# Twelve of sixteen products that nobody reads are left out between the router and the first gather of a hybrid decoder layer

## The chip, the cores and the metric

The kernel runs on one core of a Trainium2 chip. The metric is the device time of one execution in microseconds, from the first instruction to the last with a little around it; lower is better. Engines are named as in the profile: PE is TensorE's matrix products, PEld its weight loads (they run beside PE), DVE VectorE, ACT ScalarE, POOL GpSimd, SP the engine whose queue issues the DMA transfers.

## The reference

One decoder layer on 256 tokens of width 1024, in float32. A mixer block (gated DeltaNet, stick-breaking attention and RG-LRU, merged by gates) is followed by a layer norm; then a router picks two of sixteen experts for each token, and a second layer norm ends the layer:

```python
x = layer_norm(DEEPNORM_ALPHA * x + mix, ln1_g[l], ln1_b[l])
ffn = grouped_moe(x, w_router, b_router, moe_w1[l], moe_w3[l], moe_w2[l])
x = layer_norm(DEEPNORM_ALPHA * x + ffn, ln2_g[l], ln2_b[l])
```

with, inside the mixture of experts,

```python
scores = jax.nn.softmax((xf @ w_router).astype(jnp.float32), axis=-1)
...
h = jax.nn.silu(jnp.einsum('nd,edf->nef', xf, w1)) * jnp.einsum('nd,edf->nef', xf, w3)
y = jnp.einsum('nef,efd->nd', (h * gate[:, :, None]).astype(x.dtype), w2)
```

## The kernel before

The program is written out by hand, one instruction stream for each engine, and the streams meet only at semaphores (`wait_ge`, `then_inc`). Nothing reorders them: what stands in PE's function in the code is PE's order on the chip.

The layer has three parts in time. The mixer takes the first 290 us or so. Then comes a short passage, from the last products of the output projection (L1531, L1541) to the first products of the experts. The experts are the third part, a loop whose body runs once for this input (`n_rounds`), over eight pairs of experts (`PAIRS`).

The short passage is the one that the change touches. In it the engines hand work to each other in turn:

- PE makes the router's products for the second half of the tokens (`router_product(1)`, L1518).
- DVE turns them into scores, with one exponential by ACT (L1051), ranks them (L2082 to L2084, twice), and writes the mask of chosen experts, `mask_r` (L2091, semaphore `mask_ready`).
- PE counts tokens with four small products of the mask with a strict triangle and with ones (L1584 to L1587, semaphore `pos_psum`), into banks 5 and 6.
- DVE makes each token's place in its expert's slots of them (L2103) and the selection matrix `pick_r` of the first four experts (L2096, `pick_ready`). ACT copies the counts (L1057, `counts_ready`) and splits the normalised tokens into a high part `x1h` (L1040, `x1h_ready`); DVE makes the low part `x1l` (L2040, `x1_split`).
- PE gathers the tokens of these four experts: 32 products with `pick_r` into banks 4 to 7 (L1596), of which the last 8 wait for `x1_split` and signal `gathered`.
- ACT reads the gathered tokens out of the banks into `xgT` in eight pieces (L1069), and PE begins on the first pair's `w1` (L1629) as soon as the first two pieces are there.

Between these steps PE runs a helper, `keep_running(n, banks, stay, move)` (L1579). It issues n products of 128 x 128 by 512 into banks whose content nobody reads before it is written anew. It is called twice. The first call makes 12 products of the constants `ones_r` and `strict_r`, behind the router's products and ahead of the wait for the mask; the second makes 4 products of `x1h` into bank 7, behind the four mask products and ahead of the wait for `pick_r`. The second one waits for `x1h_ready` first.

In the expert part PE does, for each pair, the products of `w1`, `w3` and `w2` (all L1629), four transposes (L1115), and the scatter of the pair before back to tokens (L1654); on every second pair it also gathers for the next four experts (L1596). The weights of an expert matrix come in halves of 1 MB, 96 in all, into 20 places in SBUF. SP issues them (`load_half`, L528): 17 of them before the mask is known, the 18th behind `pos_psum`, the 19th behind `sums_begun`, the 20th behind `x1_split`, and each later one behind a step of the semaphore `used`, which PE raises in its expert products when it has read a half. So from the 21st on the transfers follow PE. PE waits for each half by `wait_half`, and for the very last columns by `last_loaded`.

At the end DVE and ACT do the second layer norm, while PE makes one more gather (32 products) that is not read when the loop ends, and four transfers store the result.

Of the kernel before, what the change touches and what calls it, by code (L numbers as in the profile page):

```python
# [89 lines left out]
def hybrid_layer(nc: bass.Bass, x, w_in, dn_conv_w, dn_a_log, dn_dt_bias, dn_norm_w, lru_conv_w,  # L90
# [3 lines left out]
    with ExitStack() as ctx:  # L94
# [6 lines left out]
        def flat(ap):  # L101
            names = "abcd"[:len(ap.shape) - 1]
            return ap.rearrange(f"p {' '.join(names)} -> p ({' '.join(names)})")

        def bc(ap, axis, n):

            a = ap.unsqueeze(axis)
            shape = list(a.shape)
            shape[axis] = n
            return a.broadcast_to(shape)  # L110


        def again(name, shape, off, dt=F32R):

            return nc.alloc_sbuf_tensor_at(name, shape, dt, offset=off)
# [61 lines left out]
        strict_r = again("strict_r", [P, P], negtri_at)  # L177
        ones_r = again("ones_r", [P, P], negtri_at + 4 * P)
# [66 lines left out]
        x1h, x1l = (flat(m[:]).rearrange("p (c k d) -> p c k d", c=TC, k=KD) for m in (xh, xl))  # L245
# [36 lines left out]
        def bank(b):  # L282
            return ps[:, b, :]
# [826 lines left out]
        def _(pe):  # L1110
# [464 lines left out]
            def keep_running(n, banks, stay, move):  # L1575

                for k in range(n):

                    mm(bank(banks[k % len(banks)]), stay, move, start=True, stop=True, skip_group_check=True)  # L1579

            keep_running(12, (7, 1, 2, 3), ones_r[:], bc(strict_r[:], 1, 4))
            pe.wait_ge(S["mask_ready"], 1)
            m0, m1 = mask_r[:, 0:N_EXP], mask_r[:, N_EXP:2 * N_EXP]
            mm(bank(5)[:, 0:32], strict_r[:], mask_r[:], start=True, stop=False, skip_group_check=True)  # L1584
# [1 line left out]
            mm(bank(6)[:, 0:N_EXP], ones_r[:], m0, start=True, stop=False, skip_group_check=True)  # L1586
            mm(bank(6)[:, 0:N_EXP], ones_r[:], m1, start=False, stop=True, skip_group_check=True  # L1587
               ).then_inc(S["pos_psum"], 1)
            pe.wait_ge(S["x1h_ready"], 1)
            keep_running(4, (7,), x1h[:, 0, 0, :], flat(x1h[:, 0, 0:4, :]))  # L1590

            def gather_products(q, parts, first, last_part):

                for k in range(2):
                    for c, half in parts:
                        last = mm(bank(4 + q)[:, k * SET:(k + 1) * SET], half[:, c, 2 * q + k, :],  # L1596
                                  pick_r[:, c, :], start=(first and k == 0 and (c, half) == parts[0]),
                                  stop=last_part and (c, half) == parts[-1], skip_group_check=True)
                return last
# [633 lines left out]
```

## Time and profile before

| | us |
|---|---|
| median of 3 runs | 526.6 |
| lowest and highest | 524.37, 1028.39 |
| the profiled execution, its own time | 525.28 |
| its span, first to last instruction | 523.6 |

The profile is of one execution. Its times are from the start of its span. `xN` is the number of instructions of a row. A float32 product is recorded as two matrix instructions, so a count in the profile can be twice that in the code. The column PEclk is the TensorE clock that was granted, as a share of full speed: 1.00 is 2.4 GHz, 0.50 is 1.2 GHz; in the 40 slices of the page it is a digit, 9 for 90% or more.

### The profile page before, as it was taken

The page shows a single profiled execution, that of the slowest core. Times are in us where ns is not written, and L with a number is a line of the kernel's source. Part 1 is how long each engine was busy: PE and PEld are TensorE (multiplying, and loading weights), DVE is VectorE, ACT ScalarE, POOL GpSimd, SP SyncE. Part 2 cuts the span into 40 slices and gives each one's busy share as a digit, 9 for nine tenths or more (in the row PEclk, how much of TensorE's full clock was granted, in tenths as well). Part 3 has the DMA queues.
Part 4 walks back from the last instruction along what each step waited for, and adds up shares of the span by engine and source line. Part 5 has one row for each costly group of instructions (what it writes and reads, how often), then busy time and mean ns, then how long its engine had stood idle before and what let it go on. Part 6 is the DMA issues. An engine that isn't in the chain of part 4 may idle for free.

```text
span 523.6 us, 7711 instructions
## 1 busy us (share of the span) xinstructions
PE 508.1 (97%) x3035; PEld 351.0 (67%) x3035; DVE 247.9 (47%) x435; ACT 209.9 (40%) x252; POOL 212.8 (41%) x190
## 2 busy tenths in 40 slices
PE   8999999999999999999999989999999999999995
PEld 8899989899987888777778853345434543454344
DVE  4699635648312987885975682203020311031106
ACT  4453693442554666888871380102010201020103
POOL 8387898677455897676991000000000000000001
PEclk9999999999999999999999999999999999999998
DMA  9865645634432563645999699999999999999992
GB/s 285 232 185 155 201 140 185 182 89 155 127 116 84 180 209 132 242 159 185 402 409 421 246 362 389 424 421 421 419 422 421 422 419 422 421 422 419 424 378 81
DMA packets 50342, 149.31 MB, mean 285 GB/s; under 512 B 6433, under 2 KB 22914, under 8 KB 38274
## 3 DMA queue, kind: packets, MB, share of 16 engines
q1 hardware_dynamic: 49056, 148.50, 75.2%
q10 hardware_dynamic: 1250, 0.31, 0.3%
q8 instruction: 24, 0.39, 0.3%
q14 instruction: 12, 0.10, 0.1%
HBM read 147.76 MB, written 1.05 MB: 284 GB/s over the span
## 4 chain that ended last, share of the span: by engine, by line
PE 85%; DVE 5%; ACT 4%; POOL 3%; issue 2%; DMA 1%; DVEq 0%; SPq 0%; ACTq 0%; POOLq 0%
PE ps L1629 32%; PE ps L1193 13%; PE ps L1149 11%; PE ps L1160 6%; POOL w_lo L739 3%; PE ps L1596 3%; PE ps L1115 3%; PE ps L1531 3%; PE ps L1654 3%; PE ps L1541 1%; PE ps L1354 1%; DMA ring<-in_w_in_dram 1%; PE ps L1421 1%; ACT w_hi L785 1%; PE ps L1343 1%
## 5 line engine op out<-in xcount | busy, mean ns | idle before, releaser
L739 POOL TENSOR_TENSOR w_lo<-ring,w_hi 128x512 fp32r<-128x512 f32 x136 | 180.7, 1360 | 58.8 <-ACT w_hi L785 57.9
L773 POOL TENSOR_TENSOR ring<-ring,dn 128x512 f32<-128x512 f32 x2 | 2.6, 1280 | 240.4 <-ACT ring L1105 240.3
L785 ACT ACTIVATE w_hi<-ring 128x2048 fp32r<-128x2048 f32 x35 | 67.0, 1916 | 46.8 <-PE ps L1193 16.8
L1629 PE MATMUL ps<-ring,qk 128*64 128x512 f32 x320 | 80.6, 593 | 0.0
L1149 PE MATMUL ps<-xh,w_hi 128*128 128x256 f32 x240 | 60.5, 292 | 0.0
L1149 PE MATMUL ps<-xl,w_hi 128*128 128x256 f32 x240 | 58.4, 283 | 0.0
L1629 PEld LDWEIGHTS ps<-ring,qk 128*64 128x64 f32 x320 | 25.8, 137 | 44.8 <-issue 44.6
L2159 DVE TENSOR_TENSOR yT<-yT,ps 128x512 f32<-128x512 f32 x8 | 5.5, 689 | 94.9 <-PE ps L1629 94.9
L1149 PEld LDWEIGHTS ps<-xh,w_hi 128*128 128x128 f32 x240 | 45.9, 191 | 1.5 <-issue 0.9
L1149 PEld LDWEIGHTS ps<-xl,w_hi 128*128 128x128 f32 x240 | 46.0, 192 | 0.5 <-issue 0.5
L1193 PE MATMUL ps<-w_hi,xh 128*128 128x512 f32 x112 | 45.0, 402 | 0.0
L1193 PE MATMUL ps<-w_hi,xl 128*128 128x512 f32 x112 | 43.8, 391 | 0.0
L1629 PE MATMUL ps<-ring,yT 128*64 128x512 f32 x160 | 42.6, 595 | 0.2 <-ACT yT L1080 0.2
L1629 PE MATMUL ps<-dn,qk 128*64 128x512 f32 x96 | 42.6, 593 | 0.0
L2171 DVE SCALAR_TENSOR_TENSOR y_slot_lo<-ps,small,y_slot_hi 128x512 fp32r<-128x512 f32 x16 | 12.0, 751 | 56.7 <-ACT y_slot_hi L1087 56.7
L1160 PE MATMUL ps<-xh,w_lo 128*128 128x256 f32 x256 | 34.4, 285 | 0.9 <-DVE w_lo L1738 0.9
L1087 ACT ACTIVATE y_slot_hi<-ps,small 128x512 fp32r<-128x512 f32 x16 | 11.0, 687 | 54.5 <-PE ps L1629 54.5
L1160 PEld LDWEIGHTS ps<-xh,w_lo 128*128 128x128 f32 x256 | 32.1, 192 | 1.2 <-DVE w_lo L1738 1.2
L1080 ACT ACTIVATE yT<-ps 128x512 f32<-128x512 f32 x8 | 4.8, 598 | 62.9 <-PE ps L1115 62.9
L1193 PE MATMUL ps<-w_lo,xh 128*128 128x512 f32 x112 | 29.2, 399 | 0.0
L1629 PEld LDWEIGHTS ps<-ring,yT 128*64 128x64 f32 x160 | 13.2, 137 | 22.2 <-issue 21.0
L1078 ACT ACTIVATE yT<-ps 128x512 f32<-128x512 f32 x8 | 4.8, 597 | 50.0 <-PE ps L1629 50.0
(350 smaller groups left out, 994.7 us busy)
## 6 DMA issues: line engine op xcount, KB each, us to landing
ring<-in_moe_w_dram SPq DMA_DIRECT2D x58, 1024.0 KB, 18.5
dn<-in_moe_w_dram SPq DMA_DIRECT2D x18, 1024.0 KB, 21.2
ring<-in_w_in_dram SPq DMA_DIRECT2D x17, 1024.0 KB, 6.5
ring<-in_w_merge_dram SPq DMA_DIRECT2D x12, 1024.0 KB, 5.1
tmp<-in_moe_w_dram SPq DMA_DIRECT2D x10, 1024.0 KB, 17.4
late_home<-in_moe_w_dram SPq DMA_DIRECT2D x4, 1024.0 KB, 21.0
xin<-in_moe_w_dram SPq DMA_DIRECT2D x4, 1024.0 KB, 22.6
ring<-in_w_up_dn_dram SPq DMA_DIRECT2D x2, 1024.0 KB, 6.4
```

Source lines behind the costliest of these rows:

```text
L739: last = nc.gpsimd.tensor_tensor(lo_place(n)[:, part], raw_unit(n)[:, part], hi_place(n)[:, part].bitcast(F32), ALU.subtract)
L785: nc.scalar.activation(hi_place(n), raw_unit(n), ACT.Copy).then_inc(S["hi_ready"], 1)
L1087: nc.scalar.activation(y_slot_hi[:, half * 512:(half + 1) * 512], bank(6 + half), ACT.Copy, scale=slot_gate[:, i % 2:i % 2 + 1]).then_inc( ...
L1115: return nc.tensor.transpose(dst, src, ident[0:k, 0:k])
L1149: mm(dst[j], wh[:, k, o:o + P], rhs[:, k, :], start=(k == 0 and rhs is x_hi and j % 2 == 0), stop=False, skip_group_check=True)
L1160: last = mm(dst[j], wl[:, k, o:o + P], x_hi[:, k, :], start=False, stop=(k == ks - 1), skip_group_check=True)
L1193: last = mm(bank(ROW_BANKS[r][c]), x[:, KD // 2 * second + k, c * P:(c + 1) * P], (wh if part < 2 else wl)[:, k, :], start=(part < 2 and n ...
L1531: mm(mix_part(c, n, cols_n), part[:, k, :], wh[:, k, cols_n], start=(kh == 0 and k == 0 and part is mh), stop=False, skip_group_check=True)
L1596: last = mm(bank(4 + q)[:, k * SET:(k + 1) * SET], half[:, c, 2 * q + k, :], pick_r[:, c, :], start=(first and k == 0 and (c, half) == par ...
L1629: last = mm(dst[e * SLOTS:(e + 1) * SLOTS, :], lhsT[:, half * steps + k, e * SLOTS:(e + 1) * SLOTS], w[:, k, n * 512:(n + 1) * 512], start ...
L1654: last = mm(bank(2 * c + half), pickT[:, i % 2, c * P:(c + 1) * P], part[:, half * 512:(half + 1) * 512], start=False, stop=False, skip_gr ...
L2171: stt(y_slot_lo[:, part], bank(6 + half), slot_gate[:, i % 2:i % 2 + 1], y_slot_hi[:, part].bitcast(F32), ALU.mult, ALU.subtract).then_inc ...
```

## The change

The first call of `keep_running` makes 4 products where it made 12, one into each of the four banks. The second call, with its wait for `x1h_ready`, is gone; the wait for `x1h_ready` at the count of both halves, ahead of the gather, stays. Nothing that is read changes.

```diff
-            keep_running(12, (7, 1, 2, 3), ones_r[:], bc(strict_r[:], 1, 4))
+            keep_running(4, (7, 1, 2, 3), ones_r[:], bc(strict_r[:], 1, 4))
             pe.wait_ge(S["mask_ready"], 1)
...
             mm(bank(6)[:, 0:N_EXP], ones_r[:], m1, start=False, stop=True, skip_group_check=True
                ).then_inc(S["pos_psum"], 1)
-            pe.wait_ge(S["x1h_ready"], 1)
-            keep_running(4, (7,), x1h[:, 0, 0, :], flat(x1h[:, 0, 0:4, :]))
-
```

On PE, from the end of the router's products (L1518) to the products of the mask (L1584 to L1587), the two programs differ like this; `ps` is PSUM, `gwb` the router's weights times the norm's gain, `qk` the place of the transposed tokens:

```order
 L1518 MATMUL ps<-gwb,qk 128x16
-L1579 MATMUL ps<-strict_r,ones_r 128x512 x12
+L1579 MATMUL ps<-strict_r,ones_r 128x512 x4
 L1584 MATMUL ps<-mask_r,strict_r 128x32 [waits mask_ready]
 L1585 MATMUL ps<-mask_r,ones_r 128x16
 L1586 MATMUL ps<-mask_r,ones_r 128x16
 L1587 MATMUL ps<-mask_r,ones_r 128x16
```

Eight products ahead of the wait for the mask are gone, and what waits and what follows is the same.

On PE, from the mask products to the first gather, before (`xh` and `xl` hold `x1h` and `x1l`):

```order
L1584 MATMUL ps<-mask_r,strict_r 128x32 [waits mask_ready]
L1585 MATMUL ps<-mask_r,ones_r 128x16
L1586 MATMUL ps<-mask_r,ones_r 128x16
L1587 MATMUL ps<-mask_r,ones_r 128x16
L1579 MATMUL ps<-xh 128x512 [waits x1h_ready]
L1579 MATMUL ps<-xh 128x512 x3
L1596 MATMUL ps<-pick_r,xh 128x256 [waits counts_ready,pick_ready,x1_split,x1h_ready]
L1596 MATMUL ps<-pick_r,xl 128x256
```

and now, where the gather stands three lines higher in the code:

```order
L1584 MATMUL ps<-mask_r,strict_r 128x32 [waits mask_ready]
L1585 MATMUL ps<-mask_r,ones_r 128x16
L1586 MATMUL ps<-mask_r,ones_r 128x16
L1587 MATMUL ps<-mask_r,ones_r 128x16
L1593 MATMUL ps<-pick_r,xh 128x256 [waits counts_ready,pick_ready,x1_split,x1h_ready]
L1593 MATMUL ps<-pick_r,xl 128x256
```

The four products of `x1h` between the mask products and the gather are gone, and the gather waits for the same four semaphores. DVE, ACT, POOL and SP have the same instructions in the same order.

## Rows read from the trace of the kernel before

**Rows 1.** The page: busy time and slices.

```profile
PE 508.1 (97%) x3035; PEld 351.0 (67%) x3035; DVE 247.9 (47%) x435; ACT 209.9 (40%) x252; POOL 212.8 (41%) x190
...
PEclk9999999999999999999999999999999999999998
DMA  9865645634432563645999699999999999999992
```

**Rows 2.** Chain that ended last, router to experts: start us, us, what.

```profile
298.97 1.71 PE ps L1518 x16
...
305.16 0.20 DVE mask_r L2091
305.36 0.04 issue
305.41 0.28 PE ps L1584
...
306.35 0.70 DVE pick_r L2096
307.05 0.14 issue
307.19 3.37 PE ps L1596 x26
...
311.65 8.37 PE ps L1629 x37
...
325.66 0.70 DVE yT L2159
```

**Rows 3.** Timeline of PE: start us, us, work, [idle before <- what ended it].

```profile
300.52 2.97 PE L1579 MATMUL ps<-strict_r,ones_r 128*128 128x512 f32 x12
305.41 0.28 PE L1584 MATMUL ps<-mask_r,strict_r 128*128 128x32 f32 x1 [1.92 <-DVE mask_r L2091]
...
305.76 0.26 PE L1587 MATMUL ps<-mask_r,ones_r 128*128 128x16 f32 x1
305.87 1.17 PE L1579 MATMUL ps<-xh 128*128 128x512 f32 x4
...
310.14 1.12 PE L1596 MATMUL ps<-pick_r,xl 128*128 128x256 f32 x8
311.65 0.64 PE L1629 MATMUL ps<-tmp,qk 128*64 128x512 f32 x1 [0.40 <-ACT qk L1069]
```

**Rows 4.** Line L1579: count, ns min/median/max, first and last start us.

```profile
L1579 PE MATMUL ps<-strict_r,ones_r x12: 388/389/481, 300.5 to 303.1; 128*128 128x512 f32 x12
```

**Rows 5.** Timeline of PE at the start and at the end of the span.

```profile
1.58 2.93 PE L1121 MATMUL ps<-ident 128*128 128x128 f32 x12 [1.58 <-POOL ident L687]
4.31 2.47 PE L1115 MATMUL ps<-ident,xin 128*128 128x128 f32 x16
6.61 1.95 PE L1130 MATMUL ps<-ident 128*128 128x128 f32 x16
...
518.16 0.28 PE L1596 MATMUL ps<-pick_r,xl 128*128 128x256 f32 x1
```

**Rows 6.** Lines L1121, L1130: count, ns min/median/max, first and last start us.

```profile
L1121 PE MATMUL ps<-ident x12: 421/421/582, 1.6 to 4.1; 128*128 128x128 f32 x12
...
L1130 PE MATMUL ps<-ident x16: 275/275/275, 6.6 to 8.3; 128*128 128x128 f32 x16
```

**Rows 7.** Windows: us, PE, PEld, DVE, ACT, POOL busy, PEclk, DMA share, GB/s.

```profile
519.50:520.00 0.50, 0.00 (x0) 0.00 (x0) 0.50 (x1) 0.00 (x0) 0.23 (x1) 1.00 0.93 352
520.00:520.50 0.50, 0.00 (x0) 0.00 (x0) 0.50 (x2) 0.00 (x0) 0.00 (x0) 0.97 0.01 0
520.50:521.00 0.50, 0.00 (x0) 0.00 (x0) 0.31 (x1) 0.00 (x0) 0.00 (x0) 0.50 0.78 287
```

**Rows 8.** Windows of the expert part, the same columns.

```profile
360.00:400.00 40.00, 40.00 (x196) 15.97 (x196) 6.76 (x12) 4.62 (x8) 0.00 (x0) 1.00 1.01 421
...
510.00:515.00 5.00, 4.50 (x23) 2.40 (x20) 3.20 (x5) 2.66 (x3) 0.00 (x0) 1.00 0.04 18
```

**Rows 9.** Waits of PE, 320 to 523 us: total us, times, longest us.

```profile
PE ps L1115 <- DVE yT L2159: 0.8, 1, 0.8
PE ps L1654 <- DVE y_slot_lo L2171: 0.5, 1, 0.5
PE ps L1629 <- ACT yT L1080: 0.2, 1, 0.2
```

**Rows 10.** Timeline of SP's queue.

```profile
306.05 0.33 SPq L528 DMA_DIRECT2D late_home<-in_moe_w_dram  x1
...
315.35 0.33 SPq L528 DMA_DIRECT2D tmp<-in_moe_w_dram  x1
```

## The prediction

> **What bounds the kernel now.** I read the page first. PE is busy for 97% of the span, and every slice of its granted clock but the last reads 9 [rows 1]. So PE's own rate counts almost everywhere, and what lowers it would be felt. The reader should see both: the engine is full, and it is full at the upper of its two clock levels, 2.4 GHz.
>
> The chain that ended last shows who leads in the passage of the change [rows 2]. PE ends the router's products at 300.68 us; then DVE and ACT work alone until the mask is written at 305.36. PE does the four mask products, DVE the selection matrix, which is ready at 307.05, and at 307.19 PE begins the gather. The sixteen unread products stand on no step of this chain. The timeline of PE shows where they are [rows 3]: twelve at 300.52, ended at 303.49, then 1.92 us of idle time until the mask; four at 305.87, ended at 307.04, just as the selection matrix comes.
>
> Then the expert part. PE is busy for 40.00 of 40 us there [rows 8], and PE's waits from 320 us on sum to 1.5 us, none of them for a transfer [rows 9]. Whatever delays the first expert product at 311.65 delays the end by as much.
>
> **What the removal takes off the path.** The first call loses eight products. Twelve start between 300.52 and 303.10 (the last ends at 303.49 and takes 0.389 us [rows 3, 4]), so one follows the other after 2.58/11 = 0.235 us. The four that stay end at 300.52 + 3 x 0.235 + 0.389 = 301.61. PE then waits until 305.41 for the same mask: 3.80 us in place of 1.92. Nothing is gained; what was hidden work becomes idle time. The last four ended at 307.04 and the matrix was there at 307.05, so the gather can begin at most 0.1 us earlier: the 0.14 us of "issue" [rows 2] is all that they could have cost. I count 0, with 0.1 us of gain as the bound.
>
> **What the removal may put on the path: the clock.** Three stretches of this trace bear on it.
>
> - At the start of the span PE runs its first twelve 128-column products 0.228 us apart ((4.31 - 1.58)/12) and 0.421 us long; the same products in L1130 are 0.275 us long and (8.28 - 6.61)/15 = 0.111 us apart [rows 5, 6] (8.28 is the end at 8.56 less 0.275). That is the half rate, 1.2 GHz, and then the full one. The PEclk digit doesn't show it, the spacing does. When it rose: the sixteen L1115 products take 4.31 to 6.61, so n at 0.228 and 16 - n at 0.111 with n about 4.5: at 5.3 us. PE had then been working without a break for 3.7 us.
> - At the end PE's last product runs from 518.16 to 518.44 [rows 5]. Granted clock 1.00 until 520.00, a mean of 0.97 in the next half microsecond, 0.50 after it [rows 7]: (1 - 0.97)/(1 - 0.50) x 0.5 = 0.03 us of that half are low, so it fell at 520.47, 2.03 us after the last product.
> - In the passage of the change PE stands for 1.92 us and the clock doesn't fall; the products after it are as short as ever [rows 3].
>
> So 1.92 us of standing was survived once and 2.03 us were not. The changed kernel stands for 3.80 us, nearly twice the stretch that brought the clock down. I take it that the clock falls, at about 301.61 + 2.03 = 303.6, ahead of the mask products. The second stretch now also holds no dense work: four mask products, then 1.2 us of nothing. That speaks for a late rise.
>
> The price has two terms.
>
> *The mask products at half rate.* Four products, each with a weight load of 128 columns like those of L1121. Their spacing goes from 0.11 (305.41 to 305.76 in three steps [rows 3]) to 0.228, the last one's length from 0.26 to about 0.26 + (0.421 - 0.275) = 0.41. Together 3 x 0.11 + 0.15 = 0.5 us. DVE waits for `pos_psum` and PE for DVE, so this is on the path whole: the gather begins at 307.7. Bounds: 0 (the clock falls only behind them) and 0.5.
>
> *The gather and the first expert products at half rate.* From 307.7 until the clock rises PE does half the work that it would have done, and half of that time is lost. How long that is, the trace shows once: 3.7 us from the first product at the start of the span. There the work was dense from the first product. Here a thin stretch comes before, so I take 4.5 us, lost 2.25. In products: the 256-column ones follow at 0.12 us (310.14 to 311.26 for eight, 0.28 the last [rows 3]); at twice that, 4.5/0.24 = 18.75 are done where 37.5 would have been. It all falls within the 32 products of the gather, the last eight of which are at full rate again, so the wait of 0.40 us for ACT's first pieces stays. Bounds: from half of the start's time, 1.85 (lost 0.9), to twice it, 7.4 (lost 3.7).
>
> Here the Trainium skill has a price of its own, in TensorE: Matmul & The Clock Gate, section Back-to-back issue gap: cold products follow each other at their columns divided by 1.2 GHz, 213 ns for 256 columns. This trace has no cold 256-column product. By that figure 4.5 us hold 21 of them in place of 18.75, the loss is an estimated 2.0 us, and the sum would be 0.3 us less than mine.
>
> *What else moves.* SP's 18th load waits for `pos_psum` (issued at 306.05) and the 21st for PE's first expert half (315.35) [rows 10]. They move by 0.5 and by the whole delay. The loads stay in the same relation to PE, and PE waits for none of them. DVE's and ACT's instructions are the same; their waits for PE grow by what PE is late.
>
> Sum: 0 for the removed work, 0.5 for the mask products, 2.25 for what follows: 2.75 us. Against the profiled execution's own 525.28 us that is 528.0. The median of the runs shown, 526.6, is 1.3 above that execution and the lowest run 0.9 below it, so the starting point itself is good to about 1 us.
>
> **The rivals.**
>
> *The clock doesn't fall.* The idle time is then free and the time stays 525.3 us, at best 525.2. For it: before had 1.92 us of idle time without a fall. Against it: 3.80 is well beyond 2.03.
>
> *The delay is hidden by the weights.* If the expert part were paced by its transfers (421 GB/s, a DMA share of 1.01 [rows 8]), a gather that is late by 2.75 us would be made up in waits that shrink. The time would be 525.3 to 525.8. For it: the transfers do run without a pause, and stop only some microseconds before PE does (18 GB/s from 510 us on [rows 8]). Against it: there is no wait for a transfer to shrink [rows 9], and the transfers from the 21st on hang on PE.
>
> *The clock stays low into the expert part: slower.* The expert products use 64 of the 128 columns of the array (128*64 [rows 3]), which may raise the clock later than full-width work. Place: the first pair, from 311.65 to DVE's turn at 325.66 [rows 2], 14.0 us of PE work. All of it at half rate costs 14.0 more, the gather 32 x 0.12 = 3.8, the mask 0.5: 525.3 + 18.3 = 543.6. It is beyond 2% once more than 21 us of the span run at the low level, since half of that is lost. For it: one execution in three took 1028.39, about twice the others, which is what a PE at half rate throughout would give. Against it: the expert part holds the full clock at the same width for 200 us [rows 1, 8]. [...]
>
> *A gain beyond 2%* would need 10.5 us. The removed products take 8 x 0.235 + 1.17 = 3.1 us of PE in all, hidden. I see no mechanism, 1 in 100.
>
> **How the numbers follow.** Clock falls and rises within 7.4 us of the gather's start: 0.78. It doesn't fall: 0.12. Hidden by the weights: 0.05. Low into the expert part: 0.04. A gain: 0.01. A measurement of this kernel can tell about 2%, 10.5 us, from no change. The first three cases lie within that: 0.95; slower 0.04; faster 0.01. The likeliest case spans 0.9 to 4.2 us of loss on 525.28, so 526.2 to 529.5; with 1 us either way for the starting point, and the case of no fall (525.2) included down to what the lower runs would show, the range is 524.6 to 531.0.
>
> **What would show it in the profile of the changed kernel.** PE's L1579 has four products ending near 301.6, and PE's wait for the mask is 3.8 us. The window from 304 to 307 reads PEclk 0.50; mask products are 0.23 us apart, and the gather begins near 307.7. Windows of 0.5 us show the rise near 312; the first expert product is near 314.4, and PE's waits after it are as before. If PEclk stays 1.00 the second term falls and with it the forecast. If the clock is low at 307.7 but back by 309, the size is wrong. If the first expert product is late by 2.75 and the end is not, the weights paced the end. If the page shows a digit of 5 in a slice of the expert part, the slower rival holds.

## The result and the profile after

| | before | after |
|---|---|---|
| median, us | 525.22 (20 runs) | 527.01 (20 runs) |
| lowest, us | 524.11 | 525.89 |
| the profiled execution, us | 525.28 | 526.08 |
| its span, us | 523.6 | 524.3 |

The ratio is 1.0035, with a 95% interval of 1.0027 to 1.0044: 0.0035 x 525.22 = 1.84 us slower (1.4 to 2.3). That is clear of noise and far within 2%. One of before's 20 executions took 1028.39 us; it is a slow one that the ratio, made of fast runs alone, leaves out, and no trace of it was kept.

The record also has the mean granted clock of each execution: 0.987 to 0.991 in all 20 of the changed kernel, 0.994 to 1.000 in the 31 of before that ran beside the first four experiments. A mean of 0.989 over 525 us is 0.011/0.5 x 525 = 11.6 us at the lower level, where [rows 7] has 3.1 at the end of the span. So the low clock is in every execution of the changed kernel, and not only in the profiled one.

The page of the changed kernel, against [rows 1]; one digit of the clock is now a 6, in the slice from 301 to 314 us:

```profile
PE 507.9 (97%) x3023; PEld 351.5 (67%) x3023; DVE 247.0 (47%) x435; ACT 209.7 (40%) x252; POOL 214.0 (41%) x190
...
PEclk9999999999999999999999969999999999999998
```

The timeline of PE in the changed kernel, against [rows 3]:

```profile
299.36 1.72 PE L1579 MATMUL ps<-strict_r,ones_r 128*128 128x512 f32 x4
304.26 0.40 PE L1584 MATMUL ps<-mask_r,strict_r 128*128 128x32 f32 x1 [3.18 <-DVE mask_r L2088]
304.49 0.36 PE L1585 MATMUL ps<-mask_r,ones_r 128*128 128x16 f32 x1
304.71 0.36 PE L1586 MATMUL ps<-mask_r,ones_r 128*128 128x16 f32 x1
304.92 0.36 PE L1587 MATMUL ps<-mask_r,ones_r 128*128 128x16 f32 x1
306.45 0.55 PE L1593 MATMUL ps<-pick_r,xh 128*128 128x256 f32 x1 [1.17 <-DVE pick_r L2093]
...
307.45 0.41 PE L1593 MATMUL ps<-pick_r,xl 128*128 128x256 f32 x1
307.66 0.63 PE L1593 MATMUL ps<-pick_r,xh 128*128 128x256 f32 x2
308.09 0.41 PE L1593 MATMUL ps<-pick_r,xl 128*128 128x256 f32 x1
...
310.96 1.12 PE L1593 MATMUL ps<-pick_r,xl 128*128 128x256 f32 x8
312.48 0.64 PE L1626 MATMUL ps<-tmp,qk 128*64 128x512 f32 x1 [0.40 <-ACT qk L1069]
```

The mask products follow each other at 0.21 us where it was 0.11, and the gather's 256-column products at 0.21 ((308.09 - 307.45)/3) where it was 0.12. The windows of the same kernel, columns as in [rows 7], date the low clock:

```profile
299.00:299.50 0.50, 0.50 (x6) 0.50 (x6) 0.19 (x1) 0.00 (x0) 0.00 (x0) 1.00 0.84 344
299.50:300.00 0.50, 0.50 (x3) 0.38 (x3) 0.37 (x2) 0.00 (x0) 0.00 (x0) 0.76 1.04 442
...
309.50:310.00 0.50, 0.50 (x4) 0.50 (x3) 0.50 (x2) 0.00 (x0) 0.00 (x0) 0.50 0.87 262
310.00:310.50 0.50, 0.50 (x6) 0.50 (x6) 0.50 (x1) 0.00 (x0) 0.00 (x0) 1.00 0.93 328
```

A mean of 0.76 in the half microsecond from 299.50 puts the fall at 299.50 + (0.76 - 0.50)/0.50 x 0.5 = 299.76, and the rise is at 310.00. So PE ran at 1.2 GHz for 10.2 us, and the clock fell while PE worked on the first two of its unread products. I date all falls and rises below in this way.

Two differences give the cost in this execution. From the first mask product to the gather: 306.45 - 304.26 = 2.19 us, before 307.19 - 305.41 = 1.78 [rows 3], so 0.41 more. From the gather to the first expert product: 312.48 - 306.45 = 6.03, before 311.65 - 307.19 = 4.46, so 1.57 more. Together 1.98 us.

The two profiled executions differ by only 0.80 us, because the changed one was 1.16 us early when it came to the passage (299.36 against 300.52 for L1579). That comes from far ahead of the change: the execution of before has a wait of PE for DVE's first `w_lo` near 13 us which the other lacks. Timeline of PE in before:

```profile
13.99 2.17 PE L1160 MATMUL ps<-xh,w_lo 128*128 128x256 f32 x16 [0.95 <-DVE w_lo L1738]
```

The executions of before lie in groups about 1.1 us apart (near 524.4, 525.5 and 526.6), and other profiles of kernels that are the same up to this point have the wait or lack it, so this is a matter of the execution, not of the change. The ratio over 20 runs each averages over it.

In the expert part PE's waits are those of [rows 9], line by line:

```profile
PE ps L1115 <- DVE yT L2156: 0.8, 1, 0.8
PE ps L1651 <- DVE y_slot_lo L2168: 0.5, 1, 0.5
PE ps L1626 <- ACT yT L1080: 0.2, 1, 0.2
```

From the start of the first expert product to the end of the span it is 523.6 - 311.65 = 211.95 us in before and 524.3 - 312.48 = 211.82 in the changed kernel.

### The profile page after: what moved, and what is told of

Its sections match the earlier page's. It is cut to its first block, busy times and chain, and to the rows that moved or that the text cites. A ratio compares the mean times of both kernels' runs of the same rounds, so it can differ in the third digit from the quotient of the medians.

```text
span 524.3 us, 7687 instructions
## 1 busy us (share of the span) xinstructions
PE 507.9 (97%) x3023; PEld 351.5 (67%) x3023; DVE 247.0 (47%) x435; ACT 209.7 (40%) x252; POOL 214.0 (41%) x190
## 3 DMA queue, kind: packets, MB, share of 16 engines
HBM read 147.76 MB, written 1.05 MB: 284 GB/s over the span
## 4 chain that ended last, share of the span: by engine, by line
PE 87%; DVE 4%; ACT 3%; POOL 3%; issue 2%; DVEq 0%; POOLq 0%; ACTq 0%
PE ps L1626 32%; PE ps L1193 13%; PE ps L1149 11%; PE ps L1160 6%; PE ps L1115 3%; PE ps L1593 3%; POOL w_lo L739 3%; PE ps L1531 3%; PE ps L1651 3%; PE ps L1541 1%; PE ps L1354 1%; PE ps L1421 1%; ACT w_hi L785 1%; PE ps L1177 1%; PE ps L1343 1%
```

## The experiments

Ratios are against the kernel before on the same chip, with 95% intervals. The first four ran together, then those with dense work, with eight and with twenty products and with the doubled gather in the changed kernel, then the last two, with sixteen products and before once more.

### The first call alone

```diff
-            keep_running(12, (7, 1, 2, 3), ones_r[:], bc(strict_r[:], 1, 4))
+            keep_running(4, (7, 1, 2, 3), ones_r[:], bc(strict_r[:], 1, 4))
```

> The kernel before with the first call cut from 12 to 4 products and the second call of 4 kept. Theory A (the cause is what stands ahead of the mask: 8 fewer products): the clock is low when the mask products start, mask products to first expert product takes about 2 us longer than before's 6.24 us, and the time is 1.5 to 2.5 us above before; the four kept products run at half rate, end 0.3 us behind the selection matrix at most, so nothing more is lost. Theory B (the clock falls already in the thin stretch of router products and transposes, whatever stands behind): before itself falls in some executions too, and this kernel differs from before only in how often. Rival C (the second call is what matters): no difference from before, within 0.3 us.

Measured: 526.42 us, ratio 1.002 (1.0007 to 1.0033), 1.05 us slower. In its profile the clock was low from 301.5 to 311.8. The four kept products of `x1h` took 2.05 us in place of 1.17, so the gather began 2.73 us behind the first mask product (before 1.78, in the changed kernel 2.19); from there to the expert part it was 5.92 us. From the first mask product to the first expert product it was 8.65 us, 2.4 more than before's 6.24.

So the first call alone brings a loss, and rival C (no difference within 0.3 us) is out. Theory A had the way right (2 us longer in the profile), but not the size: the mean of 1.05 us (0.4 to 1.7) is below most of its 1.5 to 2.5. It also had the kept products cost 0.3 us at most, and in the profile the gather began 2.73 - 2.19 = 0.54 us later behind the first mask product than in the changed kernel. The mean clock of the twelve executions was 0.988 to 0.993, all below before's 0.994. Whether the first call is more than half of the change's 1.84 us, the two intervals leave open.

### The second call alone

```diff
-            pe.wait_ge(S["x1h_ready"], 1)
-            keep_running(4, (7,), x1h[:, 0, 0, :], flat(x1h[:, 0, 0:4, :]))
```

> The kernel before with the first call of 12 kept and only the second call, 4 products of x1h ahead of the gather, left out. Theory A: same as before within 0.3 us, since PE stands only 1.2 us there, less than the 1.92 us that before survives. Rival C: the whole loss of the change, about 1.8 us, is here. The two idle stretches could also add up (1.92 and 1.2 us with four small products between them): then the clock falls in part of the executions and the loss lies between 0 and 2 us.

Measured: 525.85 us, ratio 1.0007 (0.9994 to 1.0021), not to be told from before. Its profile is the more telling. Windows of PE in it:

```profile
300.50:301.00 0.50, 0.50 (x3) 0.41 (x2) 0.23 (x2) 0.14 (x1) 0.00 (x0) 0.53 1.02 426
...
303.50:304.00 0.50, 0.50 (x3) 0.19 (x1) 0.43 (x3) 0.50 (x1) 0.00 (x0) 0.56 1.05 410
...
307.00:307.50 0.50, 0.50 (x6) 0.50 (x5) 0.50 (x1) 0.47 (x2) 0.00 (x0) 0.86 0.82 246
```

The clock was low from 300.5 to 303.9, within the twelve products, and back before the mask. It then fell a second time at 307.4, in the middle of the gather, and the gather lost 1.5 us (5.95 from its start to the first expert product). So the expectation of theory A, "same as before", lies in the interval of the mean (-0.3 to 1.1 us) and didn't hold for this execution: without the second call there can be a second fall. Seven of the twelve executions had a mean clock of 0.991 or 0.992, below all 31 of before beside them, so by this sign the second fall was in about half of them. That is the third case of the expectation. Rival C, the whole loss here, is outside the interval.

### None of the sixteen

```diff
-            keep_running(12, (7, 1, 2, 3), ones_r[:], bc(strict_r[:], 1, 4))
...
-            pe.wait_ge(S["x1h_ready"], 1)
-            keep_running(4, (7,), x1h[:, 0, 0, :], flat(x1h[:, 0, 0:4, :]))
```

> The kernel before without any of the 16 unread products. Theory A: the clock falls as in the changed kernel, and the time is the changed kernel's within 0.3 us, 1.5 to 2.5 us above before: the four products that the change kept do nothing. If they do something, this is slower than the changed kernel by up to 1 us, by a later rise.

This kernel leaves a part of the computation out as well: without any product into the whole width of banks 1, 2 and 3 the first products of the scatter no longer add to all of the norm that DVE wrote there. (That they replace it is how I read the code, and no run tested it alone.) Its instructions are otherwise the same. Measured: 526.77 us, ratio 1.003 (1.0015 to 1.0044), level with the changed kernel's 1.0035. As far as the clock goes, no effect of the four kept products can be told. The mean clock was 0.988 or 0.989 in all twelve executions. In its profile the last router product ended at 297.87 + 1.86 = 299.73, and nothing stands behind it until the mask:

```profile
297.87 1.86 PE L1518 MATMUL ps<-gwb,qk 128*128 128x16 f32 x16
```

```profile
300.00:300.50 0.50, 0.00 (x0) 0.00 (x0) 0.43 (x4) 0.00 (x0) 0.00 (x0) 1.00 0.97 410
300.50:301.00 0.50, 0.00 (x0) 0.00 (x0) 0.17 (x1) 0.23 (x1) 0.00 (x0) 0.52 1.01 426
```

The clock fell at 300.52, only 0.79 us after PE's last product.

### A delay of the first expert product, made on purpose

```diff
-            for q in range(4):
+            for q in (0, 1, 2, 3) * 2:
                 gather_products(q, [(0, x1h), (0, x1l), (1, x1h)], True, False)
```

> The kernel before in which the first 24 products of the first gather are made twice (the second pass writes the same sums anew). It tests whether a delay of the first expert product reaches the end whole. 24 products at 0.12 us are 2.9 us on PE's path. If PE paces the expert part: 2.9 us above before, within 0.4. If the weights pace it, or the transfers make it up: well under 2 us.

Measured: 527.82 us, ratio 1.0049 (1.0032 to 1.0066), 2.6 us (1.7 to 3.5); 2.9 was forecast if PE paces the expert part. In the profile the way from the first unread product to the first expert product is 313.38 - 299.34 = 14.04 us, before 11.13: 2.91 more. The waits in its expert part are those of [rows 9] to within 0.1 us. All twelve profiles say the same: the first expert product starts anywhere from 310.70 us (sixteen products) to 316.87 (dense work ahead), and the end of the span always comes 211.8 to 212.0 us behind it. The weights hide nothing.

Its timeline of PE held a surprise:

```profile
299.34 4.57 PE L1579 MATMUL ps<-strict_r,ones_r 128*128 128x512 f32 x12
304.25 0.28 PE L1584 MATMUL ps<-mask_r,strict_r 128*128 128x32 f32 x1 [0.34 <-DVE mask_r L2091]
```

Up to here this kernel is the kernel before, and its twelve products took 4.57 us where [rows 3] has 2.97. The clock had fallen here too, and nobody paid for it: they ended in time, and the mask products were back to their full-rate length of 0.28. That made theory B of the next experiment.

### Dense work ahead of the router's products

```diff
             transpose_t(1, 1, slice(2, 4))
+            keep_running(16, (0, 1, 2), ones_r[:], bc(strict_r[:], 1, 4))
             router_product(1)
```

in the changed kernel, the helper's definition moved ahead of it.

> The changed kernel with 16 more unread products of 128 x 512 between the last transposes and the router's products of the second half of the tokens, 16 x 0.235 = 3.8 us on PE's path if the clock is full. In the profiled execution of the changed kernel the clock was low from 299.76, beside its first unread product, so ahead of the idle time. Theory A (the idle time of PE ahead of the mask brings the clock down): the clock falls behind the router's products here too, the gather begins at half rate, and the time is 3.8 us above the changed kernel. Theory B (the thin stretch of transposes and router's products brings it down, and only dense work behind it brings it up again): dense work now stands in that stretch, the clock is full at the mask products, and the time is 1.8 to 2.3 us above the changed kernel, since the half-rate loss is gone.

Measured: 530.37 us, ratio 1.0088 (1.0068 to 1.0108). Above the changed kernel that is 3.4 us by the medians and (1.0088 - 1.0035) x 525.2 = 2.8 by the ratios, give or take 1.1. Theory A said 3.8, theory B 1.8 to 2.3, and the time alone doesn't decide between them. Its windows do:

```profile
297.00:305.00 8.00, 6.83 (x38) 5.64 (x38) 2.56 (x12) 1.99 (x6) 0.00 (x0) 1.00 0.96 364
305.00:305.50 0.50, 0.00 (x0) 0.00 (x0) 0.47 (x3) 0.50 (x1) 0.00 (x0) 0.68 0.81 344
305.50:315.00 9.50, 6.00 (x27) 5.93 (x28) 7.63 (x25) 6.05 (x6) 0.00 (x0) 0.50 0.55 190
```

With dense work ahead, the clock stayed full through the router's products, and fell at 305.18 in the idle time ahead of the mask, 1.06 us after PE's last product (302.93 + 1.19 = 304.12). The mask products and the gather ran at half rate, as theory A had it. So dense work ahead of the router's products doesn't prevent the fall. Whether the idle time is enough by itself isn't shown, since the thin router products still stand between.

### Eight, twenty and sixteen in the first call

The kernel before, second call kept:

```diff
-            keep_running(12, (7, 1, 2, 3), ones_r[:], bc(strict_r[:], 1, 4))
+            keep_running(8, (7, 1, 2, 3), ones_r[:], bc(strict_r[:], 1, 4))
```

> The kernel before with 8 products in the first call in place of 12 (the second call kept). If the loss grows step by step with the idle time (theory A: idle time ahead of the mask 2.86 us, more than the 2.03 us after which the clock fell at the end of the span), it lies near that of 4 products, 1.0 to 1.5 us above before. If 8 are already dense work enough to bring the clock back in most executions (theory B), it is within 0.5 us of before.

Measured: 526.58 us, ratio 1.0015 (0.9998 to 1.0032); the expected 1.0 to 1.5 us of theory A lie in the interval (-0.1 to 1.7 us), and so does theory B's half a microsecond, so this run doesn't decide. In its profile the clock fell at 304.3, in the 2.81 us of idle time. The clocks of the executions say more: in six of the twelve the mean is 0.988 to 0.991, as in the changed kernel, and these six are 1.5 us longer in the mean than the others (527.07 against 525.58).

```diff
-            keep_running(12, (7, 1, 2, 3), ones_r[:], bc(strict_r[:], 1, 4))
+            keep_running(20, (7, 1, 2, 3), ones_r[:], bc(strict_r[:], 1, 4))
```

> The kernel before with 20 products in the first call in place of 12 (the second call kept). At full rate they end at 300.52 + 19 x 0.235 + 0.39 = 305.4, just as the mask comes: free, and no idle time is left ahead of the mask. By theory A this is the fastest kernel, by up to 0.5 us faster than before, if some executions of before lose by a fall. By theory B the clock is low for some 3.4 us of them in most executions, as in the profile of the run with the doubled gather (12 products took 4.57 us in place of 2.97), so they end 1.3 us behind the mask and the time is 1 to 1.5 us above before.

Measured: 525.05 us, ratio 0.9992 (0.9976 to 1.0009), level with before. In its profile the clock was low from 301.0 to 304.4, the twenty products took 6.40 us and the mask products began at 306.95, with no wait for the mask, which was written at 305.54: 1.4 us late, as theory B had it. But by their clocks only six of the twelve executions did that: their mean is 0.994 or 0.995 and their time 525.56 to 526.88. The other six have 0.998 or 1.000 and took 524.05 to 524.54, as before's fastest group. So theory B had the mechanism right and was wrong on "most": its 1 to 1.5 us for the mean lie outside the interval (-1.3 to 0.5), and theory A's gain of up to 0.5 lies in it.

```diff
-            keep_running(12, (7, 1, 2, 3), ones_r[:], bc(strict_r[:], 1, 4))
+            keep_running(16, (7, 1, 2, 3), ones_r[:], bc(strict_r[:], 1, 4))
```

> The kernel before with 16 products in the first call in place of 12. At full rate they end 1 us ahead of the mask; with a fall beside the first of them they end 0.3 to 0.6 us behind it. Between 12 and 20, which were level: the same as before within 0.3 us. A gain of more than that would mean that the idle time of 1.92 us still costs before something in many executions.

Measured: 524.42 us, ratio 0.9993 (0.9984 to 1.0001), 0.4 us faster (-0.1 to 0.8). The expected 0.3 us either way lies in the interval, and so does a small gain. Seven executions with a mean clock of 0.997 or more took 524.31 to 524.47, four with 0.995 or 0.996 took 524.68 to 524.73: about the 0.3 us that a fall beside the sixteen was expected to cost. No number of products between 12 and 20 is measurably better than 12.

### The doubled gather in the changed kernel

The edit of the doubled gather, made in the changed kernel.

> The changed kernel with the first 24 products of the first gather made twice. If what the low clock costs is set by the time until it rises (half of about 3.5 us behind the gather's start), whatever work stands there, this is 2.9 us above the changed kernel, as the same edit was 2.5 us above before. If the clock rose only with the number of products, or if the gather were the only work that suffers, it would be up to 2.9 us more than that.

Measured: 529.41 us, ratio 1.008 (1.0054 to 1.0106). Above the changed kernel that is (1.008 - 1.0035) x 525.2 = 2.4 us (1.0 to 3.8), as the same edit was 2.6 above before. With twice the work behind the fall, the profile lost 1.96 us of gather in 4.45 us of low clock, the same 0.44 per us as the changed kernel. The low clock costs by its time, not by the amount of work that waits behind it. The clock fell in the idle time here, at 304.5, and was back at 311.3.

### The kernel before, once more

> The kernel before, unchanged, for a second profile of it. In the profiles with 12 or 20 products in the first call the clock fell beside the first of them (at 299.3, 300.5 and 301.0 us) and was back 3.4 us later, ahead of the gather. If before is spared by luck alone, its second profile shows the same fall in some executions, the twelve products then take about 4.6 us in place of 2.97, and mask products to first expert product still takes 6.24 us: the loss is hidden. If before never falls, the twelve take 2.97 us again.

Measured: 525.32 us, ratio 0.9996 (0.9982 to 1.001). The same program with a second profile, its timeline of PE:

```profile
298.99 1.86 PE L1518 MATMUL ps<-gwb,qk 128*128 128x16 f32 x16
300.69 4.58 PE L1579 MATMUL ps<-strict_r,ones_r 128*128 128x512 f32 x12
305.59 0.28 PE L1584 MATMUL ps<-mask_r,strict_r 128*128 128x32 f32 x1 [0.31 <-DVE mask_r L2091]
...
311.84 0.64 PE L1629 MATMUL ps<-tmp,qk 128*64 128x512 f32 x1 [0.40 <-ACT qk L1069]
```

and its windows:

```profile
301.00:301.50 0.50, 0.50 (x4) 0.40 (x3) 0.47 (x3) 0.00 (x0) 0.00 (x0) 0.99 1.08 459
301.50:302.00 0.50, 0.50 (x3) 0.41 (x2) 0.25 (x2) 0.12 (x1) 0.00 (x0) 0.50 0.89 377
...
304.50:305.00 0.50, 0.50 (x3) 0.27 (x1) 0.43 (x3) 0.50 (x1) 0.00 (x0) 0.60 1.00 393
305.00:312.00 7.00, 6.14 (x44) 5.18 (x44) 5.78 (x17) 5.68 (x8) 0.00 (x0) 1.00 0.92 328
```

The kernel before falls too: at 301.5, and it is back at 304.9, all of it under the twelve products. The mask products come 0.31 us after them at full rate, and from the first mask product to the first expert product it is 311.84 - 305.59 = 6.25 us, as in the first profile (6.24). The loss is hidden whole here. The executions bear that out: of before's fastest group those with a mean clock of 1.000 took 524.38 to 524.63 us, and those with 0.995, low for some 5 us where the end of [rows 7] has 3.1, took 524.19 to 524.60. It isn't hidden always: one execution of before, beside the second set of experiments, had 0.991 and took 528.27 us, its longest but for the one of 1028.39.

## Why the prediction was right, and where it was not

**The direction and the path: shown.** The removed products took nothing off the path; the clock fell and its price went to the end whole. The doubled gather measures that last step: 2.91 us put in ahead of the first expert product, 2.6 (1.7 to 3.5) out at the end, and in every profile the end follows the first expert product by 211.8 to 212.0 us. The rival that the weights hide the delay fell with it. The clock did fall in the changed kernel, so the rival that it doesn't fell, and it came back during the gather, at 310.0, so the rival that it stays low into the expert part fell too. The execution of 1028.39 us, which the prediction counted for that rival, stays unexplained.

**When and why the clock falls: wrong.** The prediction had it fall at 303.6, brought down by 3.80 us of idle time. In the profile of the changed kernel it fell at 299.76, before the idle time began, after a stretch of transposes and 16-column router products in which PE hardly stood. The kernel before falls there in some executions as well (its second profile, and those with 12 or 20 products), and my argument from "1.92 us of standing was survived" rested on one execution in which it happened not to. A fall in the idle time exists too: without any of the sixteen, with dense work ahead of the router's products, with 8 products in the first call, and in the changed kernel with the doubled gather. But it came 0.79, 1.06, 2.5 and 3.6 us after PE's last product, so the 2.03 us of the prediction is no threshold.

So the clock falls beside the unread products or in the idle time. That the thin work ahead (transposes and 16-column products) brings it down in the first case is argued from what stands there, not shown: with dense work put ahead of the router's products one profile had the fall in the idle time instead, and no run takes the thin work away. What decides in an execution whether and where it falls, no run here settles. What the removed products did is plainer. Where the clock fell beside the unread products, it was back after 3.4 us in all four profiles with twelve or twenty of them, and after 10.2 us in both profiles with four. The eight did not keep the clock up; with them it was back before anyone on the path needed PE.

The forecast came out near in spite of this step, and that is luck: the sum asks only that the clock is low at the mask products and when it rises, not when it fell.

**The mask products at half rate: 0.41 us, predicted 0.5.** Their low spacing is 0.21 us; I had taken 0.228 from the products at the start of the span. The last one is 0.36 us long, not 0.41.

**The gather at half rate: 1.57 us in the profile, predicted 2.25.** Both factors were high. The clock was low for 3.55 us behind the gather's start, not 4.5. And a microsecond at the low clock costs 0.44, not 0.5: the products follow at 0.213 us against 0.12, and 1 - 0.12/0.213 = 0.44. That spacing is the figure of the Trainium skill that the prediction had set beside its own (TensorE: Matmul & The Clock Gate, section Back-to-back issue gap: columns divided by 1.2 GHz, so 213 ns for 256), and the trace now agrees with it, not with my doubling of 0.12. At the full clock the spacing is 0.013 us more than half of 0.213; what that is, no run shows. Seven profiles bear the product out, each with the time low after the gather's start and the loss between there and the first expert product:

| kernel | low, us | lost, us | lost per us |
|---|---|---|---|
| changed | 3.55 | 1.57 | 0.44 |
| first call alone | 3.5 | 1.46 | 0.42 |
| none of the sixteen | 4.1 | 1.81 | 0.44 |
| doubled gather in the changed one | 4.45 | 9.30 - 2.88 - 4.46 = 1.96 | 0.44 |
| dense ahead of the router | 5.4 | 2.39 | 0.44 |
| second call alone | 3.4 | 1.49 | 0.44 |
| eight in the first call | 3.8 | 1.60 | 0.42 |

The low time itself differs from one profile to the next by 2 us, and 4.5, which the prediction took from one rise at the start of the span plus a guess, lies inside what was seen; the mean over the runs is what came out lower, 1.84 us for the whole change against 2.75.

**The second call: priced at nothing, half true.** Alone it changes the mean by 0.4 us with an interval that holds 0, but without it there was a second fall, within the gather in the profile and by the mean clocks in seven executions of twelve. In the changed kernel, where the clock is low at that point anyway, the price of its removal doesn't show apart.

## What to carry to other kernels

Work that nobody reads can be free and still be worth its place: look at what the engine clock does in the stretch, in more than one execution, before taking it out. A single profile that shows a full clock doesn't show that the clock is safe there; here the same program had it full in one and low in the next, and its time was the same because the unread products stood where nobody waited. The mean clock of every execution, set beside its time, shows what one profile can't. Values that nobody reads are also no proof that a product can go: the kernel with none of the sixteen leaves a part of the computation out. What a low clock costs is its time behind the first step on the path, times one minus the ratio of the two spacings, and the spacings are to be read for the shape in question, not doubled.

## What the runs showed of the hardware

- The clock fell with PE idle for no more than 0.34 us at a time in the 6 us before it: in the second profile of before at 301.5, 0.8 us into the twelve products, after transposes, eight 256-column products and router products of 16 columns. In idle time it fell from 0.79 us (none of the sixteen) to 3.6 us (doubled gather in the changed kernel) after the last product, and 1.92 us passed without a fall in the first profile of before.
- With twelve dense products behind such a fall the clock was back at 304.9, after which it stayed up through the 1.2 us between mask products and gather when four more dense products stood there, and in one profile without these four it fell again at 307.4, while the gather was already running at full rate.
- The executions of before came in groups 1.1 us apart. A wait of PE near 13 us (0.95 us in the first profile of before), present in some profiles and absent in others, is one likely cause; with twenty products the shorter and the longer executions differ by the mean clock as well. What brings the wait about is open.
